# Sample attention products in the 128x64 weight shape, and a pair's values directly ahead of the next pair's scores

### What does this kernel compute?

```python
def fox_sample(q, k_all, v_all, logf_all, past):
    B, T = q.shape[:2]
    Ft = jnp.cumsum(logf_all, axis=1).transpose(0, 2, 1)
    s = jnp.einsum('bqhd,bshd->bhqs', q, k_all).astype(jnp.float32) * SCALE
    s = s + Ft[..., past:, None] - Ft[..., None, :]
    kpos = jnp.arange(k_all.shape[1])
    qpos = past + jnp.arange(T)
    s = jnp.where(kpos[None, :] <= qpos[:, None], s, NEG)
    p = jax.nn.softmax(s, axis=-1)
    o = jnp.einsum('bhqs,bshd->bqhd', p.astype(v_all.dtype), v_all)
    return o.reshape(B, T, FOX_W)
...
    # sliding-window branch, sample frames
    s = jnp.einsum('bqkgd,bskd->bkgqs', qg, k_all).astype(jnp.float32) * SCALE
    p = sink_softmax(s, sink.reshape(SWA_KV_HEADS, g)[None, :, :, None, None])
    o = jnp.einsum('bkgqs,bskd->bqkgd', p.astype(v_all.dtype), v_all)
```

### Which lines change?

The sample scores of a head take a weight tile of 128 partitions: `q_alone` holds each head's 64 sample queries on that head's 64 partitions and zeros on the other 64, so the shape is 128x64 and the other head's keys are multiplied by zero. The buffer is zeroed once; VectorE (for the rotated queries) or ScalarE (for the others) writes the two halves. The last values product runs over all 128 partitions of the third key tile, whose upper half is zero, so it is 128x64 too, and two evictions that took 64 of 128 partitions are merged with their neighbours. The values of pair p move from unit 12 + 3p to unit 11 + 3p, directly ahead of the scores of pair p + 1. Within the scores the sample product comes first, and masks, exponentials and bank numbers follow that order. Some buffers move: the zero mask of the sample goes, a row of zeros of a constant is broadcast for it, and `fz` goes to a shared region.

```diff
-    at_unit(_a + 4, "values", _p)
+    at_unit(_a + 3, "values", _p)
...
-"scores": ("s0", "s1", "s2")
+"scores": ("s2", "s0", "s1")
...
-        unhidden = sb("unhidden", [P, TS + PAST], BF16)
+        q_alone = sb("q_alone", [P, 4, 2, TS])
-        fz = sb("fz", [NH, TOK])
+        fz = within("fz", 3 * PAIRS * TOK + 5 * KEYS + 3 * KV * P, [NH, TOK])
...
+        IN_ORDER = [4, 0, 1, 2, 3]
...
                 k = kT[:, p - 3, :] if fox else kT[:, 0, :]
+                b = claim(l, ("s2", p))
+                settled()
+                for hd in range(2):
+                    mm = pe.matmul(b[hd * HD:(hd + 1) * HD, 0:TS + PAST], q_alone[:, p % 4, hd, :], k[:, TP:KEYS],
+                                   start=True, stop=True)
+                done(mm)
                 outs = []
...
-                b = claim(l, ("s2", p))
-                settled()
-                for hd in range(2):
-                    rows = slice(hd * HD, (hd + 1) * HD)
-                    mm = pe.matmul(b[rows, 0:TS + PAST], qT[rows, p, TP:TOK], k[rows, TP:KEYS],
-                                   start=True, stop=True)
-                done(mm)
...
-                         (lambda v, vc: kv[0:TS, 2, v],
-                          lambda hd: probs_t[0:TS, 2, sample + hd * TS:sample + (hd + 1) * TS], TP, TOK, False, True)]
+                         (lambda v, vc: kv[:, 2, v],
+                          lambda hd: probs_t[:, 2, sample + hd * TS:sample + (hd + 1) * TS], TP, TOK, False, True)]
...
+                    if kind == "qb":
+                        for hd in range(2):
+                            rows = slice(hd * HD, (hd + 1) * HD)
+                            sc.activation(q_alone[rows, i, hd, :], b[rows, TP:TOK], ACT.Copy, scale=SCALE)
...
-                    for g, (key, c0, w) in enumerate(GROUPS):
-                        act.wait_ge(masked, n(l, 5 * i + g + 1, 5 * PAIRS))
+                    for n_done, g in enumerate(IN_ORDER):
+                        key, c0, w = GROUPS[g]
+                        act.wait_ge(masked, n(l, 5 * i + n_done + 1, 5 * PAIRS))
...
-                    sc.copy(probs_t[:, 2, 0:P], b[:, 0:P])
-                    sc.copy(probs_t[0:TS, 2, P:2 * P], b[0:TS, P:2 * P]).then_inc(turned_act, 1)
+                    sc.copy(probs_t[:, 2, 0:2 * P], b[:, 0:2 * P]).then_inc(turned_act, 1)
...
+                    if i > 0:
+                        for hd in range(2):
+                            rows = slice(hd * HD, (hd + 1) * HD)
+                            ve.tensor_tensor(q_alone[rows, i - 1, hd, :], roped_a[rows, TP:TOK], roped_b[rows, TP:TOK],
+                                             ALU.add)
...
-                    ve.tensor_copy(kv[:, 0:2, i * P:(i + 1) * P], b[:, 0:2 * P].rearrange("p (t c) -> p t c", t=2))
-                    ve.tensor_copy(kv[0:TS, 2, i * P:(i + 1) * P], b[0:TS, 2 * P:3 * P]).then_inc(kv_turned, 1)
+                    ve.tensor_copy(kv[:, 0:3, i * P:(i + 1) * P],
+                                   b[:, 0:3 * P].rearrange("p (t c) -> p t c", t=3)).then_inc(kv_turned, 1)
...
-                                  else cb[:, CB_SWA + c0:CB_SWA + c0 + w] if key < 2 else unhidden[:])
+                                  else cb[:, CB_SWA + c0:CB_SWA + c0 + w] if key < 2
+                                  else cb[:, CB_FOX:CB_FOX + 1].to_broadcast([P, w]))
```

More of the change, by code:

```diff
@@ L190 @@
             continue
-        USES += [(k, _i) for k in {"logf": (), "rope": (), "sums": (), "root": (), "soften": (), "scores": ("s0", "s1", "s2"), "turn": ("t0", "t1", "t2"),
+        USES += [(k, _i) for k in {"logf": (), "rope": (), "sums": (), "root": (), "soften": (), "scores": ("s2", "s0", "s1"), "turn": ("t0", "t1", "t2"),
                                    "values": ("o",), "norm": ("part", "square", "mean")}.get(_s, (_s,))]
@@ L267, in build @@
         kv = within("kv", 3 * PAIRS * TOK + 5 * KEYS, [P, 3, KV * P])
-        assert 3 * PAIRS * TOK + 5 * KEYS + 3 * KV * P <= 2 * FT * TOK
+        assert 3 * PAIRS * TOK + 5 * KEYS + 3 * KV * P + TOK <= 2 * FT * TOK
         gates = sb("gates", [P, 2 * KC, TOK])
@@ L424, in released @@
                     else (kv_turned, n(l, values_count(i), 5)), "tails": (tails_turned, n(l, 1, 1)),
-                    "s0": (masked, n(l, 5 * i + 2, 5 * PAIRS)), "s1": (masked, n(l, 5 * i + 4, 5 * PAIRS)),
-                    "s2": (masked, n(l, 5 * i + 5, 5 * PAIRS)), "t0": (turned_act, n(l, 2 * i + 1, 2 * PAIRS)),
+                    "s2": (masked, n(l, 5 * i + 1, 5 * PAIRS)), "s0": (masked, n(l, 5 * i + 3, 5 * PAIRS)),
+                    "s1": (masked, n(l, 5 * i + 5, 5 * PAIRS)), "t0": (turned_act, n(l, 2 * i + 1, 2 * PAIRS)),
                     "t1": (turned_dve, n(l, i + 1, PAIRS)), "t2": (turned_act, n(l, 2 * i + 2, 2 * PAIRS)),
@@ L1560, in step @@
                         dve.wait_ge(bias_ready, n(l, i - 3, 4))
-                    for g, (key, c0, w) in enumerate(GROUPS):
+                    for g in IN_ORDER:
+                        key, c0, w = GROUPS[g]
                         b, v = spare(l, (f"s{key}", i))
@@ L1735, in _ @@
             ve.memset(stage[:, :, TOK:TP + P], 0.0).then_inc(set_once, 1)
-            ve.memset(unhidden[:], 0.0).then_inc(set_once, 1)
+            ve.memset(q_alone[:], 0.0).then_inc(set_once, 1)
             ve.memset(ones8[:], 1.0).then_inc(set_once, 1)
```

### Where does the old version spend its time?

How to read it: one execution, slowest core, us unless ns; L and a number is a source line. 1 busy time by engine, 2 the same in 40 slices (tenths; PEclk the granted TensorE clock), 3 DMA queues, 4 the chain that set the end, 5 groups by cost and what they waited for, 6 DMA issues and landing times.

```text
span 932.4 us, 16865 instructions
## 1 busy us (share of the span) xinstructions
PE 919.1 (99%) x6506; PEld 886.4 (95%) x6506; DVE 595.6 (64%) x1275; ACT 505.2 (54%) x968; POOL 73.7 (8%) x113
## 2 busy tenths in 40 slices
PE   8999999999999999999999999999999999999996
PEld 7989989999999999999989899999999999999996
DVE  4776554678866656545587755448878656655554
ACT  5765554545955555533388645544477555554331
POOL 4004230000100000000000223100000000001000
PEclk9999999999999999999999999999999999999999
DMA  9656554554465455455734645446527555457621
GB/s 233 171 141 174 135 146 113 156 143 132 140 178 144 142 160 148 145 151 146 173 93 129 177 117 152 124 120 175 156 67 217 148 158 148 141 150 198 174 85 57
DMA packets 258099, 136.59 MB, mean 146 GB/s; under 512 B 23005, under 2 KB 254488, under 8 KB 258021
## 3 DMA queue, kind: packets, MB, share of 16 engines
q1 hardware_dynamic: 253717, 125.15, 48.4%
q0 software_dynamic: 4144, 10.11, 3.8%
q10 hardware_dynamic: 160, 0.26, 0.1%
HBM read 131.03 MB, written 4.60 MB: 145 GB/s over the span
## 4 chain that ended last, share of the span: by engine, by line
PE 97%; DVE 2%; ACT 1%; issue 0%; DVEq 0%
PE bank L722 29%; PE bank L723 28%; PE bank L724 28%; PE bank L782 3%; PE bank L1013 2%; PE bank L738 1%; PE bank L742 1%; PE bank L739 1%; PE bank L985 1%; PE bank L979 1%; PE bank L976 1%; PE bank L1021 0%; PE bank L956 0%; DVE w_lo L1372 0%; DVE raw L1683 0%; PE bank L813 0%
## 5 line engine op out<-in xcount | busy, mean ns | idle before, releaser
L722 PE MATMUL bank<-act_hi,w_hi 128*128 128x320 f32 x1296 | 405.9, 313 | 1.1 <-DVE w_lo L1372 1.1
L724 PE MATMUL bank<-act_hi,w_lo 128*128 128x320 f32 x1296 | 400.5, 309 | 0.0
L723 PE MATMUL bank<-act_lo,w_hi 128*128 128x320 f32 x1296 | 400.4, 309 | 0.0
L1372 DVE TENSOR_TENSOR w_lo<-raw,w_hi 128x1024 fp32r<-128x1024 f32 (+1 forms) x235 | 283.0, 1206 | 102.3 <-ACT w_hi L1100 102.0
L1100 ACT CAST w_hi<-raw 128x1024 fp32r<-128x1024 f32 (+1 forms) x235 | 242.4, 1033 | 153.0 <-PE bank L724 146.6
L722 PEld LDWEIGHTS bank<-act_hi,w_hi 128*128 128x128 f32 x1296 | 243.3, 188 | 8.4 <-issue 4.4
L723 PEld LDWEIGHTS bank<-act_lo,w_hi 128*128 128x128 f32 x1296 | 243.4, 188 | 0.0
L724 PEld LDWEIGHTS bank<-act_hi,w_lo 128*128 128x128 f32 x1296 | 243.2, 188 | 0.0
L722 PE MATMUL bank<-h_hi,w_hi 128*128 128x320 f32 x352 | 108.9, 309 | 0.0
L724 PE MATMUL bank<-h_hi,w_lo 128*128 128x320 f32 x352 | 108.8, 309 | 0.0
L723 PE MATMUL bank<-h_lo,w_hi 128*128 128x320 f32 x352 | 108.8, 309 | 0.0
(11 more groups left out here) (232 smaller groups left out, 1012.4 us busy)
## 6 DMA issues: line engine op xcount, KB each, us to landing
raw<-in_w_in SPq DMA_DIRECT2D x59, 512.0 KB, 3.8
raw<-in_w_gate SPq DMA_DIRECT2D x44, 512.0 KB, 3.8
raw<-in_w_up SPq DMA_DIRECT2D x44, 512.0 KB, 4.5
raw<-in_w_down SPq DMA_DIRECT2D x32, 448.0 KB, 3.8
raw<-in_w_o SPq DMA_DIRECT2D x16, 512.0 KB, 4.0
raw<-in_w_down SPq DMA_DIRECT2D x16, 512.0 KB, 4.0
raw<-in_w_in SPq DMA_DIRECT2D x18, 256.0 KB, 5.2
raw<-in_w_pa SPq DMA_DIRECT2D x32, 128.0 KB, 2.9
```

What stands on the lines that cost most here:

```text
L722: pe.matmul(out, wh, hi[:, k0 + c, :], start=begin and c == 0, stop=False)
L723: pe.matmul(out, wh, lo[:, k0 + c, :], start=False, stop=False)
L724: mm = pe.matmul(out, wl, hi[:, k0 + c, :], start=False, stop=end and c == n_chunks - 1)
L1372: ve.tensor_tensor(w_lo[:, slot, :, :].rearrange("p c e -> p (c e)")[:, 0:w], raw[:, slot, 0:w], hi.bitcast(F32), ALU.subtract).then_inc(l ...
```

### How long did it take before?

| what | before |
|---|---|
| median of three runs | 936.41 us (935.61 to 936.49) |
| span of the profiled execution (no separate time is given for it) | 932.4 us |
| TensorE busy, products | 919.1 us, 99% |
| VectorE busy | 595.6 us, 64% |
| ScalarE busy | 505.2 us, 54% |
| granted TensorE clock, mean | 0.998 |

### What was expected?

The prediction took TensorE, busy for 99% of the span, to bound the kernel. Savings of 2.7 us (join) and 1.4 us (sample scores) summed to about 4.1 us, giving 932.3 us, between 930.2 and 935.3.

### What happened to the run time?

The kernel now needs 0.74% less time.

The changed kernel took 927.68 us (927.49 to 928.17) against 936.01 us for the kernel before, a ratio of 0.9926 with a 95% interval of 0.9913 to 0.9939: faster by 8.3 us, where 4.1 us were forecast and the range ended at 930.2 us. In a second comparison the changed kernel took 928.01 us and the kernel before 934.08 us: 0.9932, interval 0.9919 to 0.9946, which is 6.1 us.

A forecast was written before the change was run, and what follows sets the result against it.

The forecast's parts named there:

- TensorE sets the end: Whole kernel: TensorE busy 99% of the span; work taken from its attention stream shortens the run almost one for one.
- The term for the join: Values put right before the next pair's scores share one entry and exit: 0.19 us at each of 14 places, 2.7 us.
- The failed step: Around a pair's scores: entering from weight products costs about 0.09 us and leaving about 0.10 us beyond the normal step.
- the sample scores: A pair's four sample-score products, now with 128x64 weights: 0.09 us saved in each of 16 pairs, 1.4 us.
- the last values product: The values product for the new sample keys, now 128x64: gains a few hundredths of a us at most.
- The rival: At 14 places ScalarE's queue delays turned probabilities or split weights 0.5 us: 7 us lost, 939 us; chance of slower 0.08.

### Why the prediction found the direction and too small a size

The main cause of the gain: TensorE pays about 0.15 us each time the weight shape changes between consecutive products, for the shapes of this kernel, and the change took three of six such changes out of each place where a pair's values now run straight into the next pair's scores (a joined stretch). That shortened TensorE's stream by 5.8 us. Before, the values of a pair and the scores of the next ran as 128x128, 128x64, 64x64, 128x128 and 128x128, 64x128, 64x64, 128x128; after, as 128x128, 128x64, 64x128, 128x128. A pair's attention products went from 1.53 + 1.38 = 2.91 us to 2.42 us with the same columns streamed (a stretch is the small products between two weight products, priced by the delay of the weight products). The experiments undid the change part by part, and they form a ladder:

| kernel | changes of shape, one pair's values and the next scores | us of these | faster than before by |
|---|---|---|---|
| before | 6 | 2.91 | |
| changed, values again apart from the scores | 5 | 2.76 | 2.6 us |
| only the join | 5 | 2.71 | 0.0 us (losses elsewhere) |
| changed, last values product at 64x64 | 5 | 2.71 | 1.5 us |
| changed, sample scores last | 4 | 2.56 | 3.9 us |
| changed | 3 | 2.42 | 6.1 us in one comparison, 8.3 us in another |

The Trainium skill says the same in kind, on the page "TensorEngine Tiling (Array Packing)", section "Tiling Modes": "Mode switching requires drain". The trace agrees in that the excess sits at the seams between shapes. The page has no price; the runs give it: 0.15 us a change, and 0.20 us saved where a join replaces a return to 128x128 and a departure from it by one change between small shapes. Why a return costs a little more stays open.

One rival has to be put aside. The weight products take the split numbers (fp32r), the attention products plain float32, so the first and the last change of a stretch are changes of number format too. The turn (the transposition of the probabilities) is float32 with 128x128 weights, and its first product starts 0.14 us after the last weight product (57.60 to 57.74 below), the normal step, where a 128x64 product starts 0.24 us after it (129.81 to 130.05). So the format alone costs nothing at the entry; and between the attention products, where the other edits were made, the format does not change.

Point by point:

- That TensorE sets the end, and that time taken from its stream shortens the run one for one, was right: TensorE's stream lost 5.8 us between the two traces, and a second comparison of the same two kernels measured 6.1 us.
- The term for the join, 0.19 us from sharing one entry and one exit at 14 places, was right per place: with the join alone the stretch fell by 0.20 us. It held at 12 of the 14 places, and alone the join gained nothing in the whole (934.19 against 934.14 us).
- The failed step is the cost of the shape changes between the attention products themselves. The prediction priced a change at the two places where a weight product stands beside it, the entry (0.09 us) and the exit (0.10 us), and inside gave the sample scores 0.09 us in all 16 pairs, "but a shape change to the prompt scores remains", and the last values product "a few hundredths at most". The runs showed about 0.15 us for each change. The padded sample scores save nothing where they stand alone (with the values moved back apart the scores stretch stayed at 1.53 us) and 0.15 us behind the values: with the sample scores put last instead of first the stretch was 2.56 us instead of 2.42 us. The last values product, for 64 keys, was worth 0.15 us standing alone (1.38 to 1.23 us), and put back to 64x64 into the joined stretch it cost 0.29 us there and 4.6 us in all. Its price could be read beforehand. At the pace of the weight products (320 columns in 0.147 us), four products of 64 columns take 0.12 us; the trace before showed 0.22 us for the cached values and 0.26 us for the small product behind them, so both steps held an excess of 0.10 us or more. "A few hundredths" is what the difference of 0.22 and 0.26 gives, in which the excess cancels, because both ended in a change of shape; how the prediction came by it is not on record.
- Per joined pair: forecast 0.19 + 0.09 and a few hundredths, measured 0.20 for the join (2.91 to 2.71), 0.15 for the last values product at 128x64 (to 2.56) and 0.15 for the padded sample scores put first (to 2.42), together 0.49 us within the rounding. Over 12 pairs that is 5.8 us; the last values of the two layers give 0.3 us more and the two first pairs lose 0.3 us.
- The rival, that values so soon behind the turn must wait for ScalarE's copies of the probabilities and lose 0.5 us at every place, came true at 2 of the 14 places, where no unit lies between turn and values because that unit of the schedule is empty. TensorE after, and ScalarE's copy there (VectorE's copy of its third ended at the same 59.2 us):

```profile
57.60 0.31 PE L725 MATMUL bank<-act_hi,w_lo 128*128 128x320 f32 x1
57.74 1.03 PE L783 MATMUL bank<-cf,probs 128*128 128x128 f32 x8
59.52 0.87 PE L1015 MATMUL bank<-probs_t,kv 128*64 128x256 f32 x8 [0.74 <-ACT probs_t L1236]
```

```profile
58.81 0.37 ACT L1236 COPY probs_t<-bank 128x256 f32<-128x256 f32 x1
```

  The stretch of turn, values and scores took 4.10 us there, against 2.59 + 1.38 = 3.97 us before: the stall of 0.74 us ate the pair's 0.49 us and 0.13 us more. Elsewhere the crowding of evictions and maskings shows, but off TensorE's path. VectorE's waits for the evicted outputs went from 8.6 us to

```profile
DVE o_lo L1611 <- ACT o_hi L1240: 32.0, 14, 4.6
```

  while TensorE's wait for split weights stayed at 1.1 us.
- Of the 8.3 us of the first comparison, 5.8 us are TensorE's stream and 0.9 us an earlier start, which varies from run to run: the first weight product came at 10.76 us before, and at 9.85 and 10.21 us in two profiles of the changed kernel. Together they are the 6.7 us between the two profiled spans (932.4 and 925.7 us). The other 1.6 us are in no profile. In every run with both figures the time is 1.7 to 2.2 us above the span, so the profiled span of before, 932.4 us, goes with a time of about 934.3 us: it fits the 934.1 us of the later comparisons and not the 936.0 us of the first. So the surplus lies with the runs of before in the first comparison; what made them longer stays open. The better measure of the change is 6.1 us. The forecast range, 1.1 to 6.2 us below 936.4 us, would just have held it, while the sum of the terms, 4.1 us, stays 1.7 us below what TensorE's stream lost.

### What carries over to other kernels?

Read a stretch of small products by the distance of the starts against the columns streamed, and look for an excess that sits at the seams between weight shapes rather than in a product. Where TensorE sets the end, count the changes of shape: put products of one shape side by side, and pad an odd one with zeros when its neighbours have the larger shape (here worth 0.29 us a place); padding it where the neighbours differ anyway gave nothing here. Before moving a step closer to what feeds it, find the places where the schedule has nothing between the two.

### What did the runs show of the hardware?

Padding the sample scores to twice the partitions did not slow them: four products of 192 columns took 0.48 us to their successor with 128x64 weights (values apart from the scores) and 0.47 us with 64x64 (the kernel before), each with a change of shape on both sides. Four 64-column products with no change of shape behind them took 0.12 us to their successor, what their columns take at the pace of the weight products; with a change behind them they took 0.22 us. And the start varies by about 1 us from run to run: in seven profiles of closely related kernels the first weight product came between 9.69 and 10.76 us.
